# Seven tiles in the last mixing iteration, the gate's bias by a matmul, and a new order of the gate work in a decoder layer

### What is the reference?

```python
mix, s_a_new, s_b_new = token_mixer(x, pos, lb, ...)          # ends in  @ w_out
h = layer_norm(DN_ALPHA * x + mix, ln1_g, ln1_b)
ffn = (jax.nn.silu(h @ w_ffn_gate) * (h @ w_ffn_up)) @ w_ffn_down
h = layer_norm(DN_ALPHA * h + ffn, ln2_g, ln2_b)
gate = jax.nn.sigmoid(h @ w_ple_gate + b_ple_gate)
y = h + gate * (p.astype(h.dtype) @ w_ple_proj)
# D_MODEL 1024, D_FF 2816, PLE_DIM 256
```

### What was edited?

Seven tiles instead of five are projected in the ninth mixing iteration (two more slots, 14 and 15), so that group 0 runs seven tiles ahead. The gate's bias becomes a ninth matmul of ones against a tile `bpr` with three bf16 rows; `bpr` is made on VectorE at the start of group 2, from a broadcast load that moves behind the last residual. VectorE's bias add goes; ScalarE's tanh reads PSUM, and it and the embedding's cast stand ahead of the unit's copy. The gates of tiles 13 and 14 move one unit later, from units 19 and 20 to 20 and 21, so behind the downs of tiles 15 and 16.

```diff
-        BESIDE = [1, 3, 6, 8, 11]
+        BESIDE = [1, 3, 6, 8, 11, 14, 15]
+        K0 = len(BESIDE)
...
         GATE = [None, None] + LAST[:-2]
+        GATE[UNITS0 - 1:UNITS0 + 2] = [None] + [t for t in GATE[UNITS0 - 1:UNITS0 + 2] if t is not None]
...
-            e.dma_start(out=bpg_bc[:], in_=g.bpg.partition_broadcast(128)).then_inc(s["d_bpg"], 16)
...
-                if u + 5 < NT:
-                    x_load(e, u + 5)
+                if u + K0 < NT:
+                    x_load(e, u + K0)
                 g.stage_in(e, names[u])
...
+            e.wait_ge(s["r1"], 2 * NT)
+            e.dma_start(out=xsl[0][:], in_=g.bpg.partition_broadcast(128)).then_inc(s["d_bpg"], 16)
...
-                    e.wait_ge(s["r1"], 10)
+                    e.wait_ge(s["r1"], 2 * K0)
...
                     if t:
-                        e.wait_ge(s["gadd"], n - 1)
+                        e.wait_ge(s["gsig"], n - 1)
+                    else:
+                        e.wait_ge(s["bp"], 1)
                     for k in range(8):
-                        r = e.matmul(ps[B_W[q]][:], lhsT=hT[:, k, hs(t)], rhs=w16[:, k, half(q)], start=(k == 0), stop=(k == 7))
+                        e.matmul(ps[B_W[q]][:], lhsT=hT[:, k, hs(t)], rhs=w16[:, k, half(q)], start=(k == 0), stop=False)
+                    r = e.matmul(ps[B_W[q]][:], lhsT=onb[:], rhs=bpr[:, half(q)], start=False, stop=True)
...
-                if LAST[u] is not None:
-                    copy_down(e, NT + LAST[u])
                 t = GATE[u]
                 if t is not None:
                     for q in range(2):
-                        e.wait_ge(s["gadd"], 2 * t + q + 1)
-                        e.activation(out=gs[t % 2][:, half(q)], in_=gs[t % 2][:, half(q)], func=AF.Tanh, scale=0.5).then_inc(s["gsig"], 1)
+                        e.wait_ge(s["pe_gt"], 2 * t + q + 1)
+                        if t >= 2:
+                            e.wait_ge(s["y"], 2 * t + q - 3)
+                        e.activation(out=gs[t % 2][:, half(q)], in_=ps[B_W[q]][:], func=AF.Tanh, scale=0.5).then_inc(s["gsig"], 1)
                     if t + 2 < NT:
                         p_cast(t + 2)
+                if LAST[u] is not None:
+                    copy_down(e, NT + LAST[u])
...
+            def bias_rows():
+                b, hi = xsl[0], xsl[1][:, 0:512].bitcast(BF16)
+                e.memset(onb[:], 1.0).then_inc(s["bp0"], 1)
+                e.memset(bpr[:], 0.0).then_inc(s["bp0"], 1)
+                e.wait_ge(s["d_bpg"], 16)
+                e.tensor_copy(out=hi, in_=b[:]).then_inc(s["bp0"], 1)
+                e.wait_ge(s["bp0"], 3)
+                e.tensor_copy(out=bpr[0:1, :], in_=hi[0:1, :]).then_inc(s["bp0"], 1)
+                e.tensor_tensor(out=b[:], in0=b[:], in1=hi, op=ALU.subtract).then_inc(s["bp0"], 1)
...             # the same once more into row 32, the rest into row 64
...
             def ple(t):
-                if t == 0:
-                    e.wait_ge(s["d_bpg"], 16)
-                for q in range(2):
-                    n = 2 * t + q
-                    e.wait_ge(s["pe_gt"], n + 1)
-                    if t >= 2:
-                        e.wait_ge(s["y"], n - 3)
-                    e.tensor_tensor(out=gs[t % 2][:, half(q)], in0=ps[B_W[q]][:], in1=bpg_bc[:, half(q)], op=ALU.add).then_inc(s["gadd"], 1)
...
             for G in range(1, NG - 1):
+                if G == 2:
+                    bias_rows()
```

More of the change, by code:

```diff
@@ L79 @@
     "pe_wo r1 st mv t2 rs2 lnc lnr hb pe_g pe_u sg act pe_dn radd gsc bsc "
-    "pTb pe_gt pe_pp gadd gsig gmul y cm").split()
+    "pTb pe_gt pe_pp bp0 bp gsig gmul y cm").split()
 GROUPS = {"A": "fqgv", "B": "vkqg"}
@@ L1350, in phase_ffn @@
         wpp_bf = g.sbt(st_, "wpp_bf", [128, 2, D], BF16)
-        bpg_bc = g.sbt(st_, "bpg_bc", [128, D])
+        bpr = g.sbt(st_, "bpr", [128, D], BF16)
+        onb = g.sbt(st_, "onb", [128, 128], BF16)
         pTf = g.sbt(st_, "pTf", [128, 2, 128])
@@ L1445, in p_load @@
                 e.dma_start(out=pTf[:].rearrange("p a b -> p (a b)"), in_=g.pT_d[t]).then_inc(s["d_p0"], 16)
-            for t in range(2, 5):
+            for t in range(2, K0):
                 x_load(e, t)
@@ L1475, in wout @@
         def wout(e, t):
-            banks = (1, 2) if t < 5 else B_W
+            banks = (1, 2) if t < K0 else B_W
             if t == 0:
@@ L1481, in wout @@
                 e.wait_ge(s[sem], cnt)
-            if t == 5:
+            if t == K0:
                 e.wait_ge(s["mix"], MIXED)
@@ L1570, in pe @@
                     u = 4 * b + c
-                    if u + 5 < NT:
-                        wout(e, u + 5)
+                    if u + K0 < NT:
+                        wout(e, u + K0)
             for G in range(1, NG - 1):
@@ L1633, in act @@
                 silu(0, u // 4, u % 4)
-                if u + 4 < NT:
-                    copy_down(e, u + 4)
-                    turn(e, u + 4)
+                if u + K0 - 1 < NT:
+                    copy_down(e, u + K0 - 1)
+                    turn(e, u + K0 - 1)
             for G in range(1, NG - 1):
@@ L1663, in residual @@
                     e.wait_ge(s["d_x%d" % (t % 2)], 16 * (t // 2 + 1))
-                e.scalar_tensor_tensor(out=R[:, t, half(q)], in0=xsl[t % 2][:, half(q)], scalar=float(ALPHA), in1=ps[((1, 2) if t < 5 else B_W)[q]][:],
+                e.scalar_tensor_tensor(out=R[:, t, half(q)], in0=xsl[t % 2][:, half(q)], scalar=float(ALPHA), in1=ps[((1, 2) if t < K0 else B_W)[q]][:],
                                        op0=ALU.mult, op1=ALU.add).then_inc(s["r1"], 1)
@@ L1702, in dve @@
         def dve(e):
+            def bias_rows():
[7 more added lines that the diff above has]
+                e.tensor_tensor(out=b[:], in0=b[:], in1=hi, op=ALU.subtract).then_inc(s["bp0"], 1)
+                e.wait_ge(s["bp0"], 5)
+                e.tensor_copy(out=hi, in_=b[:]).then_inc(s["bp0"], 1)
+                e.wait_ge(s["bp0"], 6)
+                e.tensor_copy(out=bpr[32:33, :], in_=hi[32:33, :]).then_inc(s["bp0"], 1)
+                e.tensor_tensor(out=b[:], in0=b[:], in1=hi, op=ALU.subtract).then_inc(s["bp0"], 1)
+                e.wait_ge(s["bp0"], 8)
+                e.tensor_copy(out=bpr[64:65, :], in_=b[64:65, :]).then_inc(s["bp"], 1)
             def gate_mul(G, b, c):
@@ L1741, in dve @@
                 b, c = u // 4, u % 4
-                if u + 4 < NT:
-                    norm(e, u + 4)
+                if u + K0 - 1 < NT:
+                    norm(e, u + K0 - 1)
                 gate_mul(0, b, c)
@@ L1747, in dve @@
                     add_down(Gd, t)
-                if u + 5 < NT:
-                    residual(e, u + 5)
-                    stats(e, u + 5)
+                if u + K0 < NT:
+                    residual(e, u + K0)
+                    stats(e, u + K0)
             for G in range(1, NG - 1):
+                if G == 2:
+                    bias_rows()
                 for b in range(NB):
@@ L1781, in root @@
                 e.tensor_tensor(out=rs2[n % 2][:], in0=t2a[n % 2][:], in1=cm05[:, 0:1], op=ALU.pow).then_inc(s["rs2"], 1)
-            for t in range(4):
+            for t in range(K0 - 1):
                 root(t)
@@ L1788, in pool @@
             for u in range(UNITS0):
-                if u + 4 < NT:
-                    root(u + 4)
+                if u + K0 - 1 < NT:
+                    root(u + K0 - 1)
                 if u < 12:
```

### What did one profiled run look like?

One profiled execution on the slowest core, in us unless ns is written; L12 is line 12 of the kernel. 1 busy time (PEld: TensorE's weight loads), 2 busy tenths in 40 slices (PEclk: granted clock), 3 DMA queues, 4 the chain that ended last, 5 costly groups with the idle time before them and its releaser, 6 DMA issues.

```text
span 1179.8 us, 17497 instructions; the slowest of 8 cores (1166.3 to 1179.8 us)
## 1 busy us (share of the span) xinstructions
PE 1002.3 (85%) x5186; PEld 485.1 (41%) x5186; DVE 708.2 (60%) x1260; ACT 346.6 (29%) x587; POOL 313.5 (27%) x267
## 2 busy tenths in 40 slices
PE   3977777778988986786999999999999998998784
PEld 1433333343544433332345445344454453333331
DVE  0278657776687777674785344453443444777775
ACT  1545444625546563421111111111111111232221
POOL 5425351303332221031225100312022000233343
PEclk9989888978999999897999999999999999999998
DMA  9714352517242553193557400614022000223232
GB/s 297 237 23 152 105 199 81 177 60 204 86 133 86 147 126 86 33 223 90 142 152 196 135 1 1 215 57 158 1 68 98 1 10 9 72 72 94 86 94 94
DMA packets 94587, 126.95 MB, mean 108 GB/s; under 512 B 57632, under 2 KB 63136, under 8 KB 94496
## 3 DMA queue, kind: packets, MB, share of 16 engines
q1 hardware_dynamic: 40608, 112.45, 30.5%
q10 hardware_dynamic: 53888, 13.38, 6.7%
HBM read 94.61 MB, written 17.83 MB: 95 GB/s over the span
## 4 chain that ended last, share of the span: by engine, by line
PE 54%; DVE 18%; issue 9%; ACT 6%; DMA 6%; POOL 3%; ACTq 1%; DVEq 1%; POOLq 0%; SPq 0%
PE psb L1511 11%; PE psb L1520 11%; PE psb L1534 10%; PE psb L552 10%; DMA hT<-hb 3%; PE psb L1488 3%; DVE R L1722 2%; POOL rs L1781 2%; DVE st L1675 2%; DVE R L1691 2%; PE psb L610 2%; DVE Z L982 2%; DVE LF L1052 1%; PE psb L545 1%; ACT hb L1600 1%
## 5 line engine op out<-in xcount | busy, mean ns | idle before, releaser
L1511 PE MATMUL psb<-hT,wgs 128*128 128x512 bf16 (+2 forms) x880 | 184.0, 353 | 22.2 <-DMA hT<-hb 17.7
L1711 DVE TENSOR_TENSOR actb<-sgt,psb 128x512 bf16<-128x512 f32 (+2 forms) x110 | 66.7, 606 | 203.1 <-PE psb L1520 187.6
L1534 PE MATMUL psb<-wds,actb 128*128 128x512 bf16 x748 | 179.2, 379 | 5.4 <-DVE R L1722 5.3
L1520 PE MATMUL psb<-hT,wus 128*128 128x512 bf16 (+2 forms) x880 | 181.5, 350 | 0.0
L1624 ACT ACTIVATE sgt<-psb 128x512 f32<-128x512 f32 (+2 forms) x110 | 58.6, 533 | 378.1 <-PE psb L1511 364.2
L1722 DVE TENSOR_TENSOR R<-psb,R 128x512 f32<-128x512 f32 x204 | 136.9, 688 | 34.2 <-PE psb L1534 25.8
L1511 PEld LDWEIGHTS psb<-hT,wgs 128*128 128x128 bf16 x880 | 86.3, 99 | 108.0 <-issue 29.2
L552 PE MATMUL psb<-R,wA 128*128 128x512 bf16 x384 | 97.6, 405 | 25.6 <-POOL wA L231 19.6
L1520 PEld LDWEIGHTS psb<-hT,wus 128*128 128x128 bf16 x880 | 86.8, 99 | 77.9 <-issue 3.9
L1781 POOL TENSOR_TENSOR rs<-t2a,cm 128x1 f32<-128x1 f32 x34 | 45.8, 1346 | 264.7 <-DVE t2a L1680 247.3
L552 PE MATMUL psb<-R 128*128 128x512 bf16 x384 | 98.0, 402 | 13.9 <-ACT SG L742 8.2
(11 more groups left out here) (167 smaller groups left out, 1310.6 us busy)
## 6 DMA issues: line engine op xcount, KB each, us to landing
stage<-wl SPq DMA_DIRECT2D x22, 512.0 KB, 5.1
stage<-wd SPq DMA_DIRECT2D x22, 512.0 KB, 5.0
stage<-wg SPq DMA_DIRECT2D x20, 512.0 KB, 4.5
stage<-wu SPq DMA_DIRECT2D x20, 512.0 KB, 5.0
xsl<-xp SPq DMA_DIRECT2D x16, 512.0 KB, 5.2
yp<-R SPq DMA_DIRECT2D x16, 512.0 KB, 2.9
stage<-xT SPq DMA_DIRECT2D x12, 512.0 KB, 6.0
R<-wl SPq DMA_DIRECT2D x10, 512.0 KB, 8.5
```

The costliest lines, as they stand in the source:

```text
L1511: r = e.matmul(ps[B_G][:, 0:n], lhsT=wgs[G % 2][:, k, hs(c)], rhs=hT[:, k, t0:t0 + n], start=(k == 0), stop=(k == 7))
L1520: r = e.matmul(ps[bank][:, 0:n], lhsT=wus[G % 2][:, k, hs(c)], rhs=hT[:, k, t0:t0 + n], start=(k == 0), stop=(k == 7))
L1534: r = e.matmul(ps[B_D[q]][:], lhsT=actb[(G * NB + b) % 2][:, c, hs(t - BTILES[b][0])], rhs=wds[G % 2][:, c, half(q)], start=(c == 0), stop ...
L1711: e.tensor_tensor(out=actb[(G * NB + b) % 2][:, c, 0:n], in0=sgt[m % 2][:, 0:n], in1=ps[u_bank(G, m)][:, 0:n], op=ALU.mult).then_inc(s["ac ...
```

### How long did it take before?

| | us |
|---|---|
| median of 3 runs | 1183.55 (1183.23 to 1191.28) |
| the profiled execution's own time | 1181.36 |
| its span on the slowest core (core 2; all cores 1166.3 to 1179.8) | 1179.8 |
| busy: TensorE 85%, VectorE 60%, ScalarE 29%, GpSimd 27% | 1002.3, 708.2, 346.6, 313.5 |
| ninth mixing iteration's end, 455 to 497: TensorE busy, mean granted clock | 31.35 of 42.00, 0.84 |
| start of the channel mixer, 497 to 545: TensorE busy, clock, DMA share | 33.20 of 48.00, 0.83, 0.80 |
| last group, 1000 to 1080: TensorE and VectorE busy, clock | 71.19 and 60.81 of 80.00, 1.00 |
| 1080 to 1140 | 46.42 and 48.14 of 60.00, 0.99 |
| the end, 1140 to 1180 | 24.55 and 23.16 of 40.00, 0.84 |

### Did it help?

The kernel now needs 1.4% less time.

| | before | after |
|---|---|---|
| median of 5 runs, us | 1183.23 | 1165.68 |
| ratio of the kernel after to the kernel before (95% interval) | | 0.9861 (0.9828 to 0.9895) |
| the profiled execution's own time, us | 1181.36 | 1165.68 |
| its slowest core, and the spans of all cores | 1179.8 (1166.3 to 1179.8) | 1164.1 (1155.2 to 1164.1) |
| mean of the eight cores' spans | 1172.5 | 1160.1 |

The kernel is faster by 1.4% (1.0 to 1.7%). Medians are over all executions; where the cores of one die ran slow at a lower granted clock, that execution is left out of the ratio, and that die out of the readings of a profile.

What follows compares the result with a forecast made beforehand. The prediction took TensorE to wait in three places on VectorE's chain through norm, copy and transpose. Its terms, -10 - 9 - 5 + 4 = -20 us, gave 1164 us, range 1154 to 1175.

Steps and rivals of the forecast that it cites:

- The start: Start of group 0: tile 7's transpose comes two units earlier, some 5 us of the 14.49 us wait paid again; gain about 10 us.
- The bias rows: Start of group 2: seven or so operations of about 1 us hold VectorE while downs wait for its adds; about 4 us lost.
- The last group: Units of 10.70 us fall to TensorE's own 46 products, 9.9 us; over 13 units a gain of about 9 us.
- The end: After tile 12's bias add: with tile 13's gate moved from ahead of the downs, about 5 us less of 8.6 us.

### Why the prediction came out right, and which of its terms were wrong

The forecast was 1164 us, made of about 10 us gained at the start of the channel mixer, 9 in the last group, 5 at the end, and 4 lost to making the bias rows. 1165.68 was measured. The main cause is the seven tiles in the last mixing iteration: with that part alone the kernel takes 0.9903 of the time before (0.9858 to 0.9948), and the mean of the eight cores' spans falls from 1172.5 to 1160.6 us. The whole change has 0.9861 and 1160.1 us. All the rest, on the mean of the cores, sums to nearly nothing: the last group gains 4.7 us, the end 3.1, and making the bias rows loses 8.6.

- **The start: right in mechanism, too small.** It said that the transpose of tile 7, for which the second block of tiles waits, comes two units earlier, that TensorE's wait for it (8.7 to 14.5 us on the eight cores) vanishes, and that some 5 us are paid again on VectorE before the first up product. The wait is gone, and those paid again came to 0.9 and 2.6 us. The first gate product starts 7.0 us later, since two projections stand ahead of it, and group 0 takes 20.1 us less: 13 us, where 10 were said. Two gains were not in the sum: a second wait of 2.4 us, and 4.5 us of products behind the two waits that had run at a granted clock of 0.54 and 0.73 and now run at 1.00 (core 4).
- **The bias broadcast was not the cause.** Its load stood among weight loads during which transposes took up to 15.2 us instead of 3.1 (core 4 before). With that load alone moved the ratio was 0.9999, and the longest wait for tile 7 stayed between 7.9 and 14.2 us. Nor does the time of tile 7's own transpose explain the wait: on seven of the eight cores it took 4.8 to 7.0 us, where the wait was 8.7 to 10.9; with seven tiles alone it took 4.8 to 8.7 us and was not waited for, since it was issued earlier (in the whole change at 524.0 instead of 530.7 on core 4).
- **The bias rows: the mis-sized term.** "About 4 us lost" counted a stall of the downs (the last products of a unit) behind VectorE; it was 8.9 us on core 4, where from the first unit of group 2 to the third TensorE takes 19.53 instead of 10.67 us. With the arithmetic left out it takes 10.67 again and the kernel 1158.42 us, against 1165.68. VectorE is held for 9.4 us, TensorE waits 6.2 us for one add, and its next eight products take 3.57 instead of 1.89 us, at a granted clock of 0.50 from 729 to 734, where it was 0.99 from 700 to 729 and 0.98 from 734 to 760. The forecast had "seven or so operations of about 1 us", which is what they took (0.63 to 1.36 us); the two fills (1.1 us) and the clock were not in it. The copies of a single partition (1 x 1024) take 1.06 to 1.36 us, no less than those of 128 partitions (0.63 and 1.35 us). The Trainium skill (VectorE: DVE Perf Modes, the section "Why `tensor_reduce` can't reduce along partition axis") states that each partition is a pipeline of its own, streaming along the free dimension. The trace agrees: one partition saves nothing.
- **The last group: the step that failed.** It said that with the bias add off VectorE and the tanh early, TensorE's 46 products, 9.9 us, would be what is left in each of 13 units. (Its sum was slightly off: 13 times 10.70 - 9.94 is 10 us, not 9.) TensorE is what is left in a few units of 512 tokens (9.93 us). The later ones are set by a loop without TensorE, as they were before: norm, copy, issue of the transpose, silu, multiply, adds, statistics, norm. It takes 10.4 us with 512 tokens, 10.18 with 384, 9.94 with 256, though TensorE's products there are worth 9.93, 9.07 and 8.22 us. The forecast also took its 10.70 us from a unit of 384 tokens and set it against products of 512. The link that it did not see is the issue of the transpose, 1.25 us on ScalarE's queue between copy and silu. With silu put ahead of that issue, and nothing else changed, the units take 9.93, 9.07 and 8.22 us, the chain of waits holds TensorE alone, and the kernel takes 0.972 (0.9684 to 0.9755) of the time before. The Trainium skill (DMA: Bandwidth & Descriptors, "Issuing engines are not separate DMA queues") calls the sequencer's time to start a DMA usually small beside the DMA itself. Here it is 1.25 us against a median of 3.1 us from issue to landing; what made it dear is its place in the loop, not its size.
- **What brought the 4.7 us there:** 2.0 come from taking the bias add off VectorE and 2.7 from the order on ScalarE (tanh and cast ahead of the copy). With the copy put back ahead of the tanh, the 13 units take 137.2 us, between 139.2 before and 134.5 after. In a unit of 384 tokens the transpose is then issued 0.23 us sooner after the copy (1.18 instead of 1.41 us), with either order, and the unit falls from 10.41 to 10.18 us.
- **The end: wrong step.** It said that moving tile 13's gate behind the downs of tile 15 brings 5 us. With the gates left in place the end takes 41.9 us, with them moved 42.9 on the same cores: the move costs 1.0 us. The downs wait for the multiply of unit 19, which comes late by the same loop (8.46 us of an empty TensorE), and the gate's products had filled that time. Of the 3.1 us gained at the end, 2.0 come from the order on ScalarE (44.9 us without it); with the 1.0 us lost by the move, some 2 us are left, for which the lost bias add is the likely source, but no run shows it alone.

The terms' errors do not cancel: by the stages the mean of the cores fell by 12.4 us, not by 20 (3 more at the start, 4 less in the last group, 2 less at the end, 4 to 5 more lost to the rows). That the total met the measured time is in part luck: the metric is the slowest core, and that fell by more than the mean, 15.7 us between the two profiled executions. Before, the slowest was the core with the longest wait for tile 7 (14.5 us, where others waited 8.7 to 10.9); on this core group 1's second unit started 22.2 us earlier after the change, and its span fell by 21.6. The forecast had been read from that core's trace. How far the slowest core lies above the mean changes with the run (7.3 us in the profiled execution before, 2.4 to 4.9 in four after); the interval of the ratio, 1.0 to 1.7%, covers both falls.

### What carries over to other kernels?

When an engine is freed, follow the loop that goes from one unit to the next through every engine and queue, with the issue of DMAs as a link of its own, and compare it with the busiest engine's own work in each size of unit; here one swap of two instructions in that loop brought 19.0 us on the mean of the cores, where the whole change had brought 12.4. A one-off preparation goes where its engine has slack for its full length, not where a tight chain of adds begins: 9.4 us of fills and copies cost 8.9 (a better place for them was not tried). A wait costs more than its length when the products behind it run at a lower granted clock. Moving work out from ahead of a product gains nothing if the product's own input comes no sooner.

### What did the runs show of the hardware?

The issue of a DMA transpose of 128 x 1024 bf16 holds ScalarE's queue for 1.25 us (median of 34, at most 2.23, core 4 of the kernel after), where the issue of a plain store of the same tile's f32 result on SyncE takes 0.34 us. The transpose lands 3.1 us after its issue at the median; at the start of the channel mixer, where the DMA engines are busy for about 0.8 of the time, it took up to 10.7 us in the kernel after and 15.2 in the kernel before (core 4 of each). The granted clock of 0.50 after 6.2 us of waiting (that is 1.2 of the two levels 1.2 and 2.4 GHz) nearly doubled the time of the products that followed; that cost stands in no row of waits.
